# A fused Mamba-2 and windowed-attention layer on 8 cores: a pair's x transposed and weighted one place earlier, one transpose of B issued three slots earlier

## The chip, the cores and the metric

One Trainium2 chip (trn2), eight cores, no communication between them. The metric is the device time of the slowest core, in microseconds (us). Before the change: 1694.93 us, median of three runs (1692.17 to 1696.14).

## The reference

The layer maps x (4 x 8192 x 1024, float32) to an output of the same shape. After an RMSNorm one projection gives the columns of two branches:

```
h = rms_norm(x);  z, xbc, dt, q, k, v, ga = split(h @ w_in)
xbc = silu(conv5(xbc));  xs, B, C = split(xbc)        # 16 heads x 64, 2 groups x 128 states
y = ssd(xs, dt_f, A_f, B, C) + reversed(ssd(reversed ...)) + d_skip * xs    # chunks of 128
y_ssd  = rms_norm(y * silu(z))
o      = windowed attention of q, k, v: 16 heads on 4 KV heads, window 128, bias, sink
y_attn = rms_norm(o * silu(ga))
out = rms_norm(x + concat(y_ssd, y_attn) @ w_out)
```

Inside `ssd` each chunk adds B^T (decay * dt * x) to a state of 16 heads x 64 x 128, which is handed on from chunk to chunk.

## The kernel before, in words

Each core owns 32 tiles of 128 tokens (half a sequence; odd cores get theirs reversed). A backward part runs over 64 tiles in pairs, from the far end of the sequence to the near end: steps t = 0 to 32. A forward part then runs over the 32 owned tiles. The core's own pairs are those of t = 16 to 31. This text is about the near steps, t = 18 to 31, and the last step, t = 32, which projects nothing and finishes the last two pairs.

A step's order is written out by hand, for each engine, in slots (13 in a near step, 21 in the last). In a near step PE does in slot 0 the projection unit k, in slots 1 and 2 the units v0 and v1, in slots 3 to 8 the units x4, x0, x1, x2, x3, x5 and in slots 9 to 12 q0 to q3 (`pe_unit`, L587 and L620). From slot 1 on each slot begins with the score matmuls of one head pair (`pe_qk`, L749), and many have a weighted sum P V of four heads (`pe_pv`, L771) at their end. After the slots come six convolutions (L655), with four more score matmuls between them, while ACT loads the Silu table (L957) and empties the banks (L920).

Beside that a step t carries the state work of pair c = t - 2, first for tile u = 1, then for u = 0. For one tile: PE transposes x into PSUM (`pe_xT`, L684 to 697: eight transposes, L696); DVE weights it into XXd (`dv_XX`, L1157); PE multiplies B of the tile with XXd, one matmul for each half g (`pe_st`, L705), into one and the same PSUM bank, so the second waits until DVE has added the first to the state (`dv_Sadd`, L1169: the state addition); POOL copies and decays the state (`po_S`, L1351 and L1353). In the code `owned(t)` gives the pairs with the slot s0 at which their work begins. For a near step s0 = 0: transposes in slots 1 and 4, behind the slot's unit; weighting in slots 2 and 5; state matmuls in slots 2, 3, 5 and 6; additions in slots 3, 4, 6 and 7. The last step does this for pair 30 from slot 0 and for pair 31 from slot 7.

On DVE a slot goes in this order: reciprocal (`dv_rd`), state work, scaling of an attention output (`dv_o`), bias and minima of a head pair's scores (`dv_max`, L1183, two instructions; they wait until ACT has read the buffer LG that they write), and last the cast of the slot's unit (KTz L1083, v0 and v1 L1092, xpad L1065, QT L1072). ACT turns the minima's result into P with exponentials (`ac_p`, L933).

B reaches SBUF transposed, by a DMA transpose for each tile that SP issues (`sp_Bt`, L486 to 490). For pairs up to 30 this is done at the end of the step before. For pair 31 it is in slot 7 of the last step, both tiles together. SP's queue is strictly in order. In the last step it also carries the transposes of P (`ptslot`, L542: one each in slots 1, 2, 3, 5, 7, ... 17), the stores of xbc, o and S, the transpose and store of the decays (L532, L536), and the first loads of the forward part (`sp_early`, L1480 on: weights wzg, the constants Rr, hTc, xbc, S). `nst(c, u)` counts the state matmuls that stand ahead of pair c's tile u.

Of the kernel before, what the change touches and what calls it, by code (L numbers as in the profile page):

```python
# [27 lines left out]
def _build(NTH):  # L28
    NT = 2 * NTH
    NS = NTH  # L30
# [224 lines left out]
    def own(t):  # L255
        return t >= NF
# [193 lines left out]
    def nst(c, u=1):  # L450

        return 2 * c if not own(c) else 2 * NF + 4 * (c - NF) + 2 * (1 - u)
# [30 lines left out]
        sp.wait_ge(s_wc[k % 6], k // 6 + 1)  # L483
        sp.dma_start(out=dst, in_=wst[kk % 4][:]).then_inc(s_ws[kk % 4], 16)

    def sp_Bt(c):  # L486
        for u in (1, 0):
            sp.wait_ge(*freed(c, "c4"))
            sp.wait_ge(s_st, nst(c))
            sp.dma_start_transpose(out=Bt[u][:], in_=flat(xbcT[c % 2][:, u, 8:10, :])).then_inc(s_Bt[u], 16)  # L490

    def sp_xst(c):
# [6 lines left out]
    def sp_backward():  # L499
        sp.dma_start(out=cf[:], in_=cf_d).then_inc(s_cf, 16)  # L500
        sp_x(0)
        sp.dma_start(out=cb[:], in_=cb_d).then_inc(s_cb, 16)
        for k in range(6):
            sp_weight(k)
        sp_hT(0, 0)
        sp_hT(0, 1)
        sp_x(1)
        for k in range(6, W0):
            sp_weight(k)
        sp_hT(1, 0)  # L510
        sp_hT(1, 1)
        sp_x(2)
        sp.dma_start(out=Rr[1][3:67].rearrange("p d h s -> p (d h s)"), in_=sel_d).then_inc(s_sel, 16)
        sp.dma_start(out=cvb[:], in_=cvb_d).then_inc(s_cvb, 16)
        sp.dma_start(out=biasQ[:].rearrange("p a b -> p (a b)"), in_=bq_d).then_inc(s_bq, 16)
        for t in range(NS + 1):
            c = t - 2
            if c >= 0 and own(c):
                sp_xst(c)
            if t < NS and own(t):  # L520
                sp.wait_ge(s_hst, 32 * (t - NF))
                for u in range(2):
                    sp.wait_ge(s_hT[u], 16 * (t + 1))
                    sp.dma_start(out=hT_d[tile_of(t, u)], in_=flat(hT[t % 3][:, u])).then_inc(s_hst, 16)
            for k in list(wrange(t))[:6]:
                sp_weight(k)
            for s in range(nslots(t) + 1):
                J = t - 1 - NF
                if 0 <= J < NF and s == 3:
                    sp.wait_ge(s_wp, 4 * (J + 1))  # L530
                    sp.wait_ge(s_cst, 16 * J)
                    sp.dma_start_transpose(out=Wt[:], in_=flat(Wp[:])).then_inc(s_wT, 16)  # L532
                if 0 <= J < NF and s == 9:
                    i0 = tile_of(t - 1, 0)
                    sp.wait_ge(s_wT, 16 * (J + 1))
                    sp.dma_start(out=cs_d[i0:i0 + 2].rearrange("u p d s -> p u d s"),  # L536
                                 in_=Wt[:].rearrange("p (u d) s -> p u d s", u=2)).then_inc(s_cst, 16)
                for g in ptslot(t, s):
                    sp.wait_ge(s_pe, 4 * (g + 1))
                    if g >= 3:  # L540
                        sp.wait_ge(s_pv, g - 2)
                    sp.dma_start_transpose(out=pT[g % 3][:], in_=flat(P4[g % 3][:])).then_inc(s_pT[g % 3], 16)  # L542
                for m in stslot(t, s):
                    i = NTH - 1 - m
                    sp.wait_ge(s_o, 2 * (m + 1))
                    sp.dma_start(out=o_d[i], in_=flat(ob[m % 2][:])).then_inc(s_od[m % 2], 16)
                for cc, s0 in owned(t):
                    if s - s0 in (3, 6):
                        u = 1 if s - s0 == 3 else 0
                        n = 2 * (cc - NF) + 1 - u  # L550
                        sp.wait_ge(s_Sc, n + 1)
                        sp.dma_start(out=S_d[tile_of(cc, u)], in_=Sbf[n % 2][:]).then_inc(s_Sd[n % 2], 16)
                if s == (6 if t < NF - 1 else 10) and t + 2 < NS:
                    sp_hT(t + 2, 0)
                if s == (6 if t < NF - 1 else 12) and t + 2 < NS:
                    sp_hT(t + 2, 1)
                if t < NF - 1 and s == 7:
                    sp_x(t + 3)
                if t == NS:
                    if s == 2:  # L560
                        sp_xst(NS - 1)
                    if s == 7:
                        sp_Bt(NS - 1)
                    sp_early(10 + s)
            for k in wrange(t):
                if k not in list(wrange(t))[:6]:
                    sp_weight(k)
                if k - 4 >= W1 and k - 4 in wrange(t):
                    sp_wstore(k - 4)
            for k in list(wrange(t))[-4:]:  # L570
                if k >= W1:
                    sp_wstore(k)
            if 1 <= t < NS:
                sp_Bt(t - 1)
            if t >= NF - 1 and t + 3 < NS:
                sp_x(t + 3)
            if t == NS - 1:
                for n in range(10):
                    sp_early(n)
# [228 lines left out]
    def pe_backward():  # L808
# [7 lines left out]
        for t in range(NF - 1, NS + 1):  # L816
            pu = dict(punits(t))
            c = t - 2
            for s in range(nslots(t)):
                for q in qslot(t, s):  # L820
                    pe_qk(q)
                if s in pu:
                    pe_unit(t, pu[s])
                for cc, s0 in owned(t):
                    if 1 <= s - s0 <= 6:
                        u = 1 if s - s0 <= 3 else 0
                        if s - s0 in (1, 4):
                            pe_xT(cc, u)
                        else:
                            pe_st(cc, u, (s - s0 - 2) % 3)  # L830
                if c == NF - 1:
                    if s in (1, 3):
                        pe_xTf(c, 1 if s == 1 else 0)
                    if s in (5, 6):
                        pe_stf(c, s - 5)
                elif 0 <= c < NF - 1:
                    if s in (1, 2):
                        pe_xTf(c, 2 - s)
                    if s in (4, 5):
                        pe_stf(c, s - 4)  # L840
                if s == 8 and t < NS:
                    pe_cs(t)
                if t == NS and 16 <= s <= 19:
                    pe_z(0, s - 16)
                if s == 0:
                    pe.wait_ge(s_cf2[3], convs_on(lastconv(t), 3))
                for g in pvslot(t, s):
                    pe_pv(g)
            if t < NS:
                pe_convs(t)  # L850
            if t == NS - 1:
                pe_convs(NS)
# [377 lines left out]
    def dv_backward():  # L1230
# [22 lines left out]
        for t in range(NF - 1, NS + 1):  # L1253
            pu = dict(punits(t))
            c = t - 2
            for s in range(nslots(t)):
                for H in oslot(t, s):
                    dv_rd(H)
                for cc, s0 in owned(t):
                    if s - s0 == 2:  # L1260
                        dv_XX(cc, 1)
                    if s - s0 in (3, 4):
                        dv_Sadd(cc, 1, s - s0 - 3)
# [866 lines left out]
```

## Time and profile before

| | |
|---|---|
| median of three runs | 1694.93 us |
| the profiled execution, device time | 1699.27 us |
| its span on the slowest core (core 5), first to last instruction | 1698.2 us |
| spans of all cores | 1679.1 to 1698.2 us |
| mean granted TensorE clock, core 5 | 0.963 |
| busy share of the span: PE, DVE, ACT, POOL | 87%, 72%, 69%, 39% |
| chain that ended last: PE, issue, DVE, ACT, DMA, SP's queue | 50%, 12%, 11%, 9%, 9%, 7% |
| the stretch of t = 18 to 32 | about 415 to 1055 us |
| one near step | about 41 us |

How to read it: all spans, waits and rows are of core 5 in one profiled execution, and times in rows count from the start of its span. PE is TensorE's matmuls, DVE VectorE, ACT ScalarE, POOL GpSimd; SPq is SyncE's queue, whose pieces are DMA issues. A row of a timeline has its start, its duration, the engine, the line, the output and inputs, the count of instructions merged into it, and in brackets the idle time ahead of it with what released it ("issue": nothing that the profile shows). Ends of matmuls are modelled. Idle times under 0.15 us are not marked. A wait for several semaphores is put down to the one that came last.

### The profile page before, as it was taken

The numbers are of one execution on the slowest core, as the hardware profiler recorded it, in microseconds if no ns is written. First come the engines' busy times: TensorE is split into PE (matmuls) and PEld (weight loads), VectorE is DVE, ScalarE is ACT, GpSimd is POOL, SyncE is SP. The second block draws the span as 40 slices with busy tenths as digits, with TensorE's granted clock in tenths as the row PEclk, the third lists the DMA queues.
The fourth block names the chain that finished last, engine by engine and source line by source line (L and its number), as shares of the span: only waits on it lengthen the run. The fifth ranks groups of instructions, "written<-read, shape, count | busy, mean of one in ns | idle before, by whom it ended". The sixth has DMA issues, their size and how long they took to land.

```text
span 1698.2 us, 53275 instructions; the slowest of 8 cores (1679.1 to 1698.2 us)
## 1 busy us (share of the span) xinstructions
PE 1481.4 (87%) x15728; PEld 1011.1 (60%) x15728; DVE 1221.4 (72%) x2961; ACT 1167.2 (69%) x2633; POOL 661.0 (39%) x838
## 2 busy tenths in 40 slices
PE   0698888889989999999999975899999999999996
PEld 0477667777767777777777752444444444444443
DVE  2467666438867787877787765787878888788884
ACT  4476666648878888888887773566666666666664
POOL 2011100001222222222222222477777777777775
PEclk9699999999999999999999986999999999999998
DMA  8789997348988999899988799877667776677663
GB/s 231 205 207 263 249 278 171 79 94 154 188 194 192 197 191 199 202 192 197 199 201 176 156 207 217 224 180 167 175 169 188 182 175 176 167 187 180 181 168 99
DMA packets 489060, 316.62 MB, mean 186 GB/s; under 512 B 417712, under 2 KB 424208, under 8 KB 488080
## 3 DMA queue, kind: packets, MB, share of 16 engines
q1 hardware_dynamic: 488784, 313.22, 79.0%
q8 instruction: 139, 2.28, 0.6%
q14 instruction: 137, 1.12, 0.2%
HBM read 139.60 MB, written 72.88 MB: 125 GB/s over the span
## 4 chain that ended last, share of the span: by engine, by line
PE 50%; issue 12%; DVE 11%; ACT 9%; DMA 9%; SPq 7%; POOL 1%; DVEq 1%; ACTq 0%; POOLq 0%
PE PJ L587 16%; PE PJ L1593 8%; PE PJ L1611 7%; PE QP L749 4%; DMA xf<-x 3%; PE QP L1652 3%; SPq L471 3%; DVE Lt L1806 2%; ACT P L933 2%; PE PX L655 2%; PE QP L1639 2%; PE PX L771 2%; DMA stg<-w_in 1%; DVE LG L1183 1%; DVE CBm L1796 1%
## 5 line engine op out<-in xcount | busy, mean ns | idle before, releaser
L587 PE MATMUL PJ<-hT,w_sb 128*128 128x256 bf16 x4128 | 501.3, 277 | 23.5 <-DVE xpad L1065 9.5
L587 PEld LDWEIGHTS PJ<-hT,w_sb 128*128 128x128 bf16 x4128 | 401.7, 99 | 92.2 <-issue 33.3
L1183 DVE CUSTOM_DVE_ANT_0 LG<-QP,biasQ_sb,nsk 128x384 f32<-128x384 f32 (+1 forms) x512 | 288.7, 607 | 95.0 <-PE QP L749 90.0
L933 ACT ACTIVATE P<-LG,nm 128x384 bf16<-128x384 f32 (+1 forms) x512 | 306.1, 599 | 67.3 <-DVE nm L1183 48.9
L1593 PE MATMUL PJ<-wzg,hTc 128*128 128x512 bf16 x1024 | 244.8, 382 | 0.6 <-DMA hTc<-hTs 0.6
L1611 PE MATMUL PJ<-wo,catT 128*128 128x512 bf16 x1024 | 242.7, 381 | 0.7 <-DMA catT<-catbf 0.6
L1806 DVE SCALAR_TENSOR_TENSOR Lt<-QP,CBm 128x512 bf16<-128x512 f32 x256 | 175.5, 685 | 59.6 <-ACT QP L1715 51.4
L1593 PEld LDWEIGHTS PJ<-wzg,hTc 128*128 128x128 bf16 x1024 | 98.1, 98 | 115.6 <-issue 10.2
L1611 PEld LDWEIGHTS PJ<-wo,catT 128*128 128x128 bf16 x1024 | 98.8, 98 | 113.5 <-issue 4.0
L749 PE MATMUL QP<-KTz,QT 128*128 128x384 bf16 (+2 forms) x672 | 128.1, 300 | 37.8 <-ACT xbcT L920 31.5
L1715 ACT ACTIVATE QP<-QP 128x512 f32<-128x512 f32 x256 | 149.0, 583 | 17.0 <-PE QP L1652 16.9
L1358 POOL TENSOR_TENSOR rsx<-rsx,cf 128x2 f32<-128x2 f32 x32 | 22.1, 690 | 312.0 <-DVE rsx L1056 312.0
L1319 POOL TENSOR_TENSOR sn<-nm,cf 128x8 f32<-128x8 f32 x64 | 12.8, 200 | 288.9 <-DVE nm L1183 288.9
L1652 PE MATMUL QP<-Rr,Wc 67*128 67x512 bf16 x256 | 98.9, 387 | 28.6 <-DVE Lt L1806 28.0
L1936 POOL TENSOR_TENSOR y<-y,zs 128x512 f32<-128x512 f32 x64 | 74.1, 1157 | 101.0 <-DVE y L1844 101.0
L1710 ACT ACTIVATE th<-PJ 128x512 f32<-128x512 f32 x128 | 75.0, 586 | 51.9 <-PE PJ L1593 51.9
L1939 POOL TENSOR_TENSOR smc<-smc,cf 128x1 f32<-128x1 f32 x128 | 70.1, 548 | 75.1 <-DVE smc L1867 33.1
L933 ACT ACTIVATION_READ_ACCUMULATOR P<-LG,nm 128x1 f32 x512 | 95.9, 187 | 0.0
L1745 ACT ACTIVATE jkf<-xr 128x1024 bf16<-128x1024 f32 x32 | 33.8, 1057 | 88.5 <-DVE xr L1861 88.5
L749 PEld LDWEIGHTS QP<-KTz,QT 128*128 128x128 bf16 x672 | 54.6, 100 | 60.5 <-issue 51.5
L866 ACT ACTIVATE jkb<-xf 128x1024 bf16<-128x1024 f32 x64 | 67.2, 1050 | 33.9 <-DMA xf<-x 33.8
L1669 PEld LDWEIGHTS PX<-xB,Lt 128*128 128x128 bf16 x1024 | 62.7, 99 | 46.0 <-issue 2.4
(165 smaller groups left out, 2983.0 us busy)
## 6 DMA issues: line engine op xcount, KB each, us to landing
xf<-x SPq DMA_DIRECT2D x64, 512.0 KB, 5.7
xr<-x SPq DMA_DIRECT2D x32, 512.0 KB, 4.7
os<-ob SPq DMA_DIRECT2D x31, 512.0 KB, 3.6
oc<-os SPq DMA_DIRECT2D x31, 512.0 KB, 5.7
out<-fin SPq DMA_DIRECT2D x31, 512.0 KB, 3.4
stg<-w_in SPq DMA_DIRECT2D x24, 512.0 KB, 6.4
xbcs<-xbcT SPq DMA_DIRECT2D x32, 384.0 KB, 5.4
xbc<-xbcs SPq DMA_DIRECT2D x32, 384.0 KB, 4.2
```

The source lines that it names most:

```text
L587: m = pe.matmul(out[:, c * 256:(c + 1) * 256].rearrange("p (a b) -> p a b", a=2), w_sb[:, kc, col + c * 128:col + (c + 1) * 128], hT[t % 3 ...
L749: m = pe.matmul(bk[par][:, o * 128:(o + n) * 128], QT[t % 2][:, i % 2, j, :], KTz[:, par, j // 4, s0 * 128:(s0 + n) * 128], start=o == b0, ...
L933: ac.activation(P4[g % 3][:, (q % 2) * 2 + par, c0:384], LG[q % 4][:, par, c0:384], AF.Exp, scale=-1.0, bias=nm[m % 2][:, h:h + 1], accum_ ...
L1183: dv.tensor_tensor_reduce(out=LG[q % 4][:, par, c0:384], in0=QK[2 * (q % 2) + par][:, c0:384], in1=biasQ[:, h, c0:384], scale=-1.0, scalar ...
L1593: m = pe.matmul(zbank(key)[:], hTc[i % 2][:, kc, :], wzg[:, kc, n * 512:(n + 1) * 512], start=kc == 0, stop=True, skip_group_check=True)
L1611: m = pe.matmul(zbank(key)[:], catT[i % 2][:, kc, :], wo[:, kc, hf * 512:(hf + 1) * 512], start=kc == 8, stop=True, skip_group_check=True)
L1652: pe.matmul(LL[k % 2][:], Wc[i % 2][0:67, d, :], Rr[i % 2][0:67, d, 4 * hb:4 * hb + 4, :], start=True, stop=True, skip_group_check=True).t ...
L1710: ac.activation(th[Z % 2][:], zbank(key)[:], AF.Tanh).then_inc(s_th, 1)
L1715: ac.activation(LL[k % 2][:], LL[k % 2][:], AF.Exp).then_inc(s_Le, 1)
L1806: dv.scalar_tensor_tensor(out=Lt[k % 4][:], in0=LL[k % 2][:].rearrange("p (a b) -> p a b", a=4), scalar=BIG, in1=CBm[i % 2][d][:, g:g + 1, ...
L1936: po.tensor_tensor(y, y, zs[i % 2][:, g * 512:(g + 1) * 512], ALU.mult).then_inc(s_yz[g], 1)
L1939: po.tensor_tensor(smc[:, k:k + 1], smc[:, k:k + 1], NH1, ALU.pow).then_inc(sem, 1)
```

## The change

Three edits. On PE, the eight transposes of x for tile u = 1 go from behind slot 1's projection unit to ahead of it (behind the slot's score matmuls). On DVE, the weighting of that tile goes from slot 2 to slot 1, where it stands ahead of the slot's minima. On SP, in the last step, the DMA transpose of B for pair 31's tile u = 1 goes from slot 7 to slot 4; its wait is now for the state matmuls of pair 30's tile u = 1 (which read that buffer last) and no longer for those of both tiles. The transpose for u = 0 stays in slot 7.

```diff
@@ -483,10 +483,10 @@
         sp.wait_ge(s_wc[k % 6], k // 6 + 1)
         sp.dma_start(out=dst, in_=wst[kk % 4][:]).then_inc(s_ws[kk % 4], 16)
 
-    def sp_Bt(c):
-        for u in (1, 0):
+    def sp_Bt(c, us=(1, 0)):
+        for u in us:
             sp.wait_ge(*freed(c, "c4"))
-            sp.wait_ge(s_st, nst(c))
+            sp.wait_ge(s_st, nst(c - 1, 0) if us == (1,) else nst(c))
             sp.dma_start_transpose(out=Bt[u][:], in_=flat(xbcT[c % 2][:, u, 8:10, :])).then_inc(s_Bt[u], 16)
 
     def sp_xst(c):
@@ -559,8 +559,10 @@
                 if t == NS:
                     if s == 2:
                         sp_xst(NS - 1)
+                    if s == 4:
+                        sp_Bt(NS - 1, (1,))
                     if s == 7:
-                        sp_Bt(NS - 1)
+                        sp_Bt(NS - 1, (0,))
                     sp_early(10 + s)
             for k in wrange(t):
                 if k not in list(wrange(t))[:6]:
@@ -819,12 +821,15 @@
             for s in range(nslots(t)):
                 for q in qslot(t, s):
                     pe_qk(q)
+                for cc, s0 in owned(t):
+                    if s - s0 == 1:
+                        pe_xT(cc, 1)
                 if s in pu:
                     pe_unit(t, pu[s])
                 for cc, s0 in owned(t):
-                    if 1 <= s - s0 <= 6:
+                    if 2 <= s - s0 <= 6:
                         u = 1 if s - s0 <= 3 else 0
-                        if s - s0 in (1, 4):
+                        if s - s0 == 4:
                             pe_xT(cc, u)
                         else:
                             pe_st(cc, u, (s - s0 - 2) % 3)
@@ -1257,7 +1262,7 @@
                 for H in oslot(t, s):
                     dv_rd(H)
                 for cc, s0 in owned(t):
-                    if s - s0 == 2:
+                    if s - s0 == 1:
                         dv_XX(cc, 1)
                     if s - s0 in (3, 4):
                         dv_Sadd(cc, 1, s - s0 - 3)
```

## Rows read from the trace of the kernel before

**Rows 1.** Waits of PE, 410 to 1060 us: us in total, times, longest.

```profile
PE QP L749 <- ACT xbcT L920: 31.5, 15, 2.1
PE PX L705 <- DVE XXd L1157: 15.6, 17, 1.9
PE PX L705 <- DMA Bt<-xbcT: 9.4, 1, 9.4
```

**Rows 2.** Timeline of PE in one near step: start us, us, what, [idle before <-releaser].

```profile
669.86 0.49 PE L749 MATMUL QP<-KTz,QT 128*128 128x256 bf16 x4 [0.20 <-issue]
670.18 1.14 PE L620 MATMUL PJ<-w_sb,hT 128*128 128x288 bf16 x8
671.16 0.61 PE L696 MATMUL PX<-cb,xbcT 128*128 128x128 bf16 x8
...
674.48 0.38 PE L705 MATMUL PX<-XXd,Bt 128*128 128x512 bf16 x1 [1.04 <-DVE XXd L1157]
...
675.02 1.91 PE L587 MATMUL PJ<-hT,w_sb 128*128 128x256 bf16 x16
676.88 0.38 PE L705 MATMUL PX<-XXd,Bt 128*128 128x512 bf16 x1
```

**Rows 3.** Timeline of DVE in the same step.

```profile
669.55 1.39 DVE L1083 CAST KTz<-PJ 64x512 bf16<-64x512 f32 x2 [0.98 <-PE PJ L587]
671.25 0.62 DVE L1183 CUSTOM_DVE_ANT_0 LG<-QP,biasQ_sb,nsk 128x384 f32<-128x384 f32 x1 [0.31 <-ACT P L933]
...
672.87 1.17 DVE L1157 TENSOR_TENSOR XXd<-PX,DTD 128x1024 bf16<-128x1024 bf16 x1
...
676.07 0.67 DVE L1169 TENSOR_TENSOR Sst<-Sst,PX 128x512 f32<-128x512 f32 x1
...
680.15 1.21 DVE L1157 TENSOR_TENSOR XXd<-PX,DTD 128x1024 bf16<-128x1024 bf16 x1
```

**Rows 4.** Timeline of PE, another near step, slot 1.

```profile
710.70 0.48 PE L749 MATMUL QP<-KTz,QT 128*128 128x384 bf16 x2 [0.58 <-issue]
```

**Rows 5.** Timeline of POOL in the step of rows 2.

```profile
671.18 1.90 POOL L1353 TENSOR_TENSOR Sst<-Sst,EX 128x1024 f32<-128x1024 f32 x1
```

**Rows 6.** Timeline of ACT at the end of that step.

```profile
699.49 0.60 ACT L907 ACTIVATE QT<-PJ 128x512 bf16<-128x512 f32 x1 [0.33 <-PE PJ L587]
...
701.29 1.28 ACT L957 ACT_TABLE_LOAD   x1
```

**Rows 7.** Waits of PE in the last step, 1001 to 1056 us.

```profile
PE PX L771 <- DMA pT<-P: 4.7, 3, 2.7
PE PX L705 <- DVE XXd L1157: 4.0, 3, 1.9
```

**Rows 8.** Timeline of PE in the last step.

```profile
1011.11 0.58 PE L705 MATMUL PX<-XXd,Bt 128*128 128x512 bf16 x1 [1.46 <-DVE Sst L1169]
...
1031.44 0.59 PE L705 MATMUL PX<-XXd,Bt 128*128 128x512 bf16 x1 [9.38 <-DMA Bt<-xbcT]
```

**Rows 9.** Timeline of DVE in the last step.

```profile
1021.44 1.22 DVE L1157 TENSOR_TENSOR XXd<-PX,DTD 128x1024 bf16<-128x1024 bf16 x1
```

**Rows 10.** Chain of waits, 1000 to 1064 us: start us, us, what.

```profile
1015.44 2.37 SPq L542
...
1027.36 1.59 SPq L490
...
1029.13 1.16 SPq L490
...
1041.45 4.57 DMA pT<-P
```

**Rows 11.** Timeline of ACT in the last step.

```profile
1026.33 0.51 ACT L933 ACTIVATE P<-LG,nm 128x256 bf16<-128x256 f32 x1 [3.73 <-DMA pT<-P]
```

**Rows 12.** Windows, PE: us, PE busy (x), granted clock, DMA share, GB/s.

```profile
1022.50:1031.40 8.90, 0.00 (x0) 0.50 1.07 224
1031.40:1055.30 23.90, 16.13 (x124) 0.79 1.01 204
```


## The prediction

> **What bounds the kernel now.** The change touches only the near steps (t = 18 to 31) and the last step (t = 32), so I read PE's waits over both first. Three matter [rows 1]: 15 waits of 2.10 us at a step's end, while ACT empties the convolution banks; 17 for XXd, 15.6 us in all; one of 9.4 us for Bt. The last step holds three of the 17, with 4.0 us [rows 7], so the 14 near steps hold 11.6 us, 0.83 each. These are what the change goes for, 21 us with the wait for Bt. The question is what waits next when they go.
>
> In a near step [rows 2, 3] PE is the engine that others follow. It reaches the first state matmul (L705) in slot 2 and stands 1.04 us until XXd is weighted; the second, in slot 3, starts at 676.88, after the x4 unit (675.02) and after the first state addition on DVE (676.07 + 0.67 = 676.74). The gap of 0.14 is one hand-over from DVE to PE. It is too short to be marked as a wait, but it is one: the last step, with no unit between, shows the same matmul waiting 1.46 us for the same addition [rows 8]. So PE meets two gates 2.4 us apart, and the change opens only the first.
>
> In the last step the chain of waits [rows 10] runs through SP's queue. From 1015.44 to 1041.45 it consists of 24 issues on SP, 23.35 us together, and 2.3 us of gaps between them, none over 0.35. It has no piece of PE, DVE or ACT in that stretch, though PE stands idle 9.38 us there [rows 8].
>
> **The change, part by part.** (1) PE: the eight transposes of x (L696) go ahead of the v0 unit in slot 1. Nothing is added. They now start where v0 starts, at 670.18 instead of 671.16 [rows 2], and end at 670.18 + 0.61 = 670.79; with a hand-over of 0.14 (estimated equal to that from DVE to PE) the weighting may start at 670.93. v0 ends when the transposes ended before, so PE is at slot 2 at the same time. Their waits are on banks, sums and additions of the step before, all long over; but six wait instructions now stand between four short matmuls and the transposes instead of behind a unit of 0.98 us. The nearest row is the first score matmul of slot 1, with eight waits behind short matmuls: it stands 0.20 us in this step [rows 2] and 0.58 in the worst [rows 4] for no releaser. Six waits behind 0.32 us of matmuls cost less: bounds 0 and 0.58, and I take 0.05, as most of it is covered.
>
> (2) DVE: the weighting (XXd, 1.17 us) goes from slot 2 to slot 1, ahead of the two minima (L1183) and the casts of v0. DVE ends KTz at 669.55 + 1.39 = 670.94 and then stands 0.31 us, until ACT has read a buffer that the minima need [rows 3]. The weighting doesn't need that buffer, so it starts at 670.94, and the minima follow at 672.1, later than their buffer. Between here and the first state addition DVE has the same work in another order, without a gap: 676.07 - 671.25 = 4.82 us from its start to the addition. XXd is ready at 670.94 + 1.17 = 672.11 and the first state matmul no longer waits: its 1.04 us are gone. But the addition comes only 0.31 us earlier, at 675.76, and the second state matmul at 675.76 + 0.67 + 0.14 = 676.57 instead of 676.88. PE would be ready for it at 676.88 - 1.04 = 675.84 and stands there 0.7 us. **Of 1.04 us, 0.31 come back; the rest is a new wait, for DVE's addition.** In a step where the score matmul stands longer, the transposes end later: the gap of slot 1 is 0.20 here, 0.20 to 0.58 over the steps, and 0.30 on average (14 such rows, of which the shortest and the longest are shown), so the usual gain is 0.1 us less, 0.21. Two debits: the 0.05 of (1), and 0.04, since the weighting now runs beside POOL's multiply of the state [rows 5]; the same operation takes 1.21 us in slot 5, where it has such a neighbour, and 1.17 in slot 2 [rows 3]. That leaves 0.12 us a step, 14 x 0.12 = **1.7 us**. Bounds for a step: a gain of 0.31 (all of DVE's gap) and, with a gap of 0.58, 0.21 - 0.04 - 0.58 = -0.41; times 14, from -4.3 to +5.7 us.
>
> What is put behind the weighting: the minima end 1.2 us later than before or less. ACT's exponentials of them have an older backlog first. The x4 unit needs the bank that the casts of v0 free. Minima and casts take less than 672.87 - 671.25 = 1.62 us [rows 3], so it is free by 672.11 + 1.62 = 673.73, and x4 comes at 675.02 - 1.04 = 673.98 at the earliest [rows 2]. That is met narrowly, and a miss costs nothing while the second gate (676.57) ends last.
>
> What is won in slot 3 must get past the end of the step. ACT's last chain there starts from PE's q3 unit, which it waits for (0.33 us), and leads to the table load [rows 6] and to the 2.10 us that stay equal in every step [rows 1]. So a shift of PE moves it all, and I count the gain in full.
>
> (3) PE and DVE in the last step: there are no units, so PE's order is unchanged. The additions follow minima that don't move, and SP sets the end: 0, as explained next.
>
> (4) SP: the transpose Bt[1] (L490, 1.59 us of issue) goes from slot 7 to slot 4. Its new wait is for the state matmuls of the pair before, started at 1011.11 at the latest [rows 8]; SP gets to slot 4 only some us after 1015.44 [rows 10], so nothing stands behind a wait. What is behind it between the slots (two transposes of P, a store of S, three loads of weights and constants, a store of o) comes 1.6 us later, and after Bt[0] the queue is where it was: the sum of issues is the same. PE's wait of 9.38 us shrinks. It ends when XXd does, 1021.44 + 1.22 = 1022.66 [rows 9], or about 1022.7 instead of 1031.44: 8.7 us earlier. But the next weighted sum needs a transposed P that lands at 1026.3 before the change (ACT waited for this landing [rows 11]) and at about 1027.9 after. Bt[0] is issued by 1029.13 + 1.16 = 1030.3 as before [rows 10], and the later transposes of P are issued from SP's queue, the last of its run at 1041.45 [rows 10]. Their exponentials are long done. PE already waits 4.7 us for them before the change [rows 7], and gets there earlier to wait longer. From 1042 on nothing has moved: **0 us**. Bounds: -8.7 (all of it reaches the end) and +1.6 (the delay of the transposes is not made up).
>
> Sum: -1.7. The profiled execution took 1699.27 us (span 1698.2), 4.3 above the median of the three runs; against it the forecast is 1697.6. On the median it is 1694.93 - 1.7 = **1693.2 us**. A difference below 0.2% (3.4 us) can't be told from none here.
>
> **Where the skill says otherwise.** The window of PE's long wait has a granted clock of 0.50, the 1.2 GHz level, and the stretch behind it 0.79 with 16.13 us of busy PE [rows 12]; the pause comes first, the slow matmuls follow. "TensorE: Matmul & The Clock Gate" of the Trainium skill (Part 1) has the same order of cause: the throttled clock is the default and activity releases it. By that rule, without the pause the work behind it would be faster, which is the third rival below. On the long wait itself, "Perfetto Trace Analysis" of the Trainium skill (Optimization Strategies) says that what blocks a waiting matmul engine is what to optimise, which is the first rival; the same page (What "DMA-bound" means) has the case of an issuing engine that is solid with issues as a bound of its own, and that is what the chain shows here.
>
> **The rivals.** *The wait for Bt reaches the end.* If SP's run of issues isn't the bound but only the longest of several paths of like length, whose delays all come from the wait, the last step gets 8.7 us shorter: 1693.2 - 8.7 = 1684.5. For it: the size of the wait, and ACT and DVE idle beside it. Against: 24 issues in one run. Chance 0.13.
>
> *The transposes' waits are exposed (slower).* Place: slot 1, between the score matmul and the transposes. Price: the gap g, up to 0.58 us. It decides from g = 0.17 on (0.21 less 0.04): above it the weighting, and with it the addition, comes later than before. At 0.58 it costs 0.41 x 14 = 5.7 us: 1700.7. For it: the gaps of 0.20 to 0.58 at the neighbouring matmul. Against: that one has more waits and less in front. Chance 0.12, of which 0.06 above 3.4 us.
>
> *The clock.* Without the pause the later PE work of the last step runs at 2.4 GHz. At most 16.13 x (1 - 0.79) = 3.4 us: 1689.8. Against: those matmuls end in waits for P [rows 7], and the idle time only moves. Chance 0.05.
>
> *The first gate is the only one.* All 11.6 us of the near steps come back: 1694.93 - 11.6 = 1683.3. Against: the arithmetic of (2) and the 1.46 us [rows 8]. Chance 0.04.
>
> *It doesn't do what it says.* XXd isn't earlier at all, since the transposes or a busy DVE hold it, and the time stays 1694.9. Chance 0.04.
>
> **How the numbers follow.** My forecast has 0.62; within it a gain above 3.4 us needs 0.24 us a step, which the best steps reach: 0.10 of the 0.62. Faster by over 0.2%: 0.13 + 0.05 + 0.04 + 0.10 = 0.32. Slower: 0.06, and 0.02 for the bound of SP: 0.08. Same: 0.60. The range runs from the first rival, 1684.5 less 0.5 for its rounding, to 1697.5, which is a gap g of 0.35. It leaves out the all-gates case (0.04), the worst of the exposed waits (0.08) and some of the first rival (0.05).
>
> **What would show it.** Right: PE's waits for XXd in the near steps are gone, and waits for the state addition (L1169) of 0.5 to 0.8 us stand at the second state matmul; DVE's gap of 0.31 ahead of the minima is gone; the step's period is 0.1 to 0.3 us shorter. In the last step PE's 9.38 us are split into waits for transposed P and Bt[0], while SP's run of issues and the distance from its first transposed P to PE's last weighted sum stay within 1 us. Wrong: no wait at L705 at all; a gap ahead of L696 with no releaser over 0.17 us; a last step over 3 us shorter.

## The result, and the profile after

The changed kernel takes 1701.88 us (median) against 1692.89 us for the kernel before beside it, 14 executions each. The ratio is 1.0043, with a 95% interval of 1.0022 to 1.0063: **0.43% slower, about 7 us**. (The comparison leaves disturbed executions out, so a ratio and a quotient of medians need not agree.) The forecast was 1693.2 us, no change that can be told, with 0.08 for slower. It was wrong.

The waits of PE from 410 to 1060 us in the changed kernel, as in [rows 1] for before. Its slowest core is core 2, and the changed code moves line numbers: L707 was L705, L698 was L696, L751 was L749.

```profile
PE QP L751 <- ACT xbcT L925: 29.4, 14, 2.1
PE PX L707 <- DVE Sst L1174: 20.7, 16, 2.4
PE PX L773 <- DMA pT<-P: 6.7, 6, 2.4
...
PE PX L698 <- issue: 4.3, 14, 0.4
...
PE PX L707 <- DMA Bt<-xbcT: 3.5, 1, 3.5
...
PE PX L707 <- DVE XXd L1162: 0.8, 1, 0.8
```

The waits for the banks after the convolutions (QP) are much as before (29.4 and 31.5 us), and 6.7 us are for a transposed P. The waits for XXd are gone from the near steps, as forecast (one of 0.8 us is left, in the last step), and so are 6 of the 9.4 us for Bt. In their place stand 20.7 us for the state addition, not the 10 that 14 x 0.7 would give, and 4.3 us ahead of the transposes with no releaser, 14 times: 0.31 each. Such a gap over 0.17 us was what the prediction had named as a sign of being wrong.

The timeline of PE in one near step, beside [rows 2]:

```profile
660.34 0.49 PE L751 MATMUL QP<-KTz,QT 128*128 128x256 bf16 x4 [0.25 <-issue]
661.12 0.61 PE L698 MATMUL PX<-cb,xbcT 128*128 128x128 bf16 x8 [0.29 <-issue]
661.56 1.14 PE L622 MATMUL PJ<-w_sb,hT 128*128 128x288 bf16 x8
...
667.98 0.38 PE L707 MATMUL PX<-XXd,Bt 128*128 128x512 bf16 x1 [1.23 <-DVE Sst L1174]
```

and of DVE in the same step, beside [rows 3]:

```profile
659.98 1.39 DVE L1088 CAST KTz<-PJ 64x512 bf16<-64x512 f32 x2 [1.26 <-PE PJ L589]
661.97 1.22 DVE L1162 TENSOR_TENSOR XXd<-PX,DTD 128x1024 bf16<-128x1024 bf16 x1 [0.60 <-PE PX L698]
663.11 0.61 DVE L1188 CUSTOM_DVE_ANT_0 LG<-QP,biasQ_sb,nsk 128x384 f32<-128x384 f32 x1
...
664.62 0.19 DVE L1197 RECIPROCAL rd<-dn 128x8 f32<-128x8 f32 x1
665.05 0.69 DVE L1208 TENSOR_TENSOR ob<-PX,rd 128x512 f32<-128x512 f32 x1 [0.24 <-DVE rd L1197]
...
667.16 0.68 DVE L1174 TENSOR_TENSOR Sst<-Sst,PX 128x512 f32<-128x512 f32 x1
```

Count from the start of KTz's cast, which is 669.55 before and 659.98 here. The second state matmul comes 7.33 us after it before the change and 8.00 us after it now; the state addition ahead of it 6.52 and 7.18 us. Three things make the 0.66 us. **The weighting starts at 1.99 us**, where the minima used to start at 1.70 (they are the row at 663.11 now, 3.13 behind KTz), 0.29 later: DVE is free at 1.39 and stands 0.60 us for the transposes, which start 0.78 us behind their score matmul; without their waits it is 0.33, as an experiment below shows. These 0.45 us are counted from start to start; the profile marks 0.29 of them as idle, since it counts from the modelled end of the matmul before. **0.32 us are lost behind the reciprocal**: from its start to the scaling that reads it (L1208) it is now 0.43 us, since nothing stands between them. Before, the weighting did (0.11 us from the reciprocal's start to the next operation), and hid it:

```profile
672.76 0.19 DVE L1192 RECIPROCAL rd<-dn 128x8 f32<-128x8 f32 x1
672.87 1.17 DVE L1157 TENSOR_TENSOR XXd<-PX,DTD 128x1024 bf16<-128x1024 bf16 x1
673.96 0.68 DVE L1203 TENSOR_TENSOR ob<-PX,rd 128x512 f32<-128x512 f32 x1
```

The last 0.05 us are the weighting itself, 1.22 us at its new place against 1.17.

A table by stage needs three marks of each core: the first and last cast of KTz (t = 15 and t = 31) and the forward part's first decay matmul. Means over the eight cores of each profile, in us:

| kernel | first to last KTz cast | last KTz cast to first decay matmul |
|---|---|---|
| before | 631.6 (628.9 to 637.8) | 98.1 (96.9 to 99.0) |
| after | 637.9 (635.0 to 640.4) | 99.2 (97.9 to 100.9) |

(In brackets: the lowest and the highest core.) Seven of the eight cores of before lie below 632, and all of after at 635 and more. The parts ahead of these marks (312.1 and 311.5) and behind them (643.3 and 643.0) are the same. So the loss is 6.3 us up to the last cast, with 13 changed near steps in it, and 1.1 us behind, where the fourteenth near step lies (0.7 us by its offset).

### The profile page after: what moved, and what is told of

Same layout as the page of the kernel before. It is cut to its first block, busy times and chain, and to the rows that moved or that the text cites. A ratio compares the mean times of both kernels' runs of the same rounds, so it can differ in the third digit from the quotient of the medians.

```text
span 1695.5 us, 53153 instructions; the slowest of 8 cores (1687.2 to 1695.5 us)
## 1 busy us (share of the span) xinstructions
PE 1463.6 (86%) x15606; PEld 1004.9 (59%) x15728; DVE 1223.2 (72%) x2961; ACT 1167.3 (69%) x2633; POOL 662.5 (39%) x838
## 4 chain that ended last, share of the span: by engine, by line
PE 51%; issue 13%; DVE 11%; ACT 10%; DMA 8%; SPq 5%; DVEq 1%; POOL 1%; ACTq 0%; another core or an unknown queue 0%; POOLq 0%
PE PJ L589 17%; PE PJ L1598 8%; PE PJ L1616 7%; PE QP L751 4%; ACT P L938 3%; PE QP L1657 2%; DVE Lt L1811 2%; PE PX L657 2%; SPq L471 2%; DVE LG L1188 2%; DMA xf<-x 2%; PE PX L773 2%; PE QP L657 2%; DMA stg<-w_in 1%; DMA pT<-P 1%
## 5 line engine op out<-in xcount | busy, mean ns | idle before, releaser
L589 PE MATMUL PJ<-hT,w_sb 128*128 128x256 bf16 x4128 | 497.7, 275 | 22.6 <-ACT xpad L905 10.8
L1616 PE MATMUL PJ<-wo,catT 128*128 128x512 bf16 x992 | 238.4, 380 | 4.2 <-DMA catT<-catbf 2.7
L1616 PEld LDWEIGHTS PJ<-wo,catT 128*128 128x128 bf16 x1024 | 98.6, 98 | 115.1 <-issue 5.2
L751 PE MATMUL QP<-KTz,QT 128*128 128x384 bf16 (+2 forms) x672 | 125.5, 294 | 40.7 <-ACT xbcT L925 31.5
L751 PEld LDWEIGHTS QP<-KTz,QT 128*128 128x128 bf16 x672 | 53.7, 99 | 62.0 <-issue 52.7
```

The lines of the kernel that those rows point to most:

```text
L589: m = pe.matmul(out[:, c * 256:(c + 1) * 256].rearrange("p (a b) -> p a b", a=2), w_sb[:, kc, col + c * 128:col + (c + 1) * 128], hT[t % 3 ...
L751: m = pe.matmul(bk[par][:, o * 128:(o + n) * 128], QT[t % 2][:, i % 2, j, :], KTz[:, par, j // 4, s0 * 128:(s0 + n) * 128], start=o == b0, ...
L1616: m = pe.matmul(zbank(key)[:], catT[i % 2][:, kc, :], wo[:, kc, hf * 512:(hf + 1) * 512], start=kc == 8, stop=True, skip_group_check=True)
```

## The experiments

All offsets in the tables are medians over the 14 near steps of core 1, read from the timelines, in us from the start of the step's KTz cast. "Addition" is the start of the first state addition, "2nd state" that of the second state matmul. The near stage runs from the first to the last KTz cast and the last stage from there to the first decay matmul, both as means of eight cores of one profiled execution.

| kernel | transposes | weighting | addition | 2nd state | near stage | last stage | ratio to before, 95% interval |
|---|---|---|---|---|---|---|---|
| before | 1.68 | 3.33 | 6.52 | 7.34 | 631.6 | 98.1 | |
| after | 1.17 | 2.02 | 7.21 | 8.03 | 637.9 | 99.2 | 1.0043, 1.0022 to 1.0063 |
| near steps alone | 1.18 | 2.03 | 7.24 | 8.06 | 638.1 | 99.2 | 1.0054, 1.0023 to 1.0084 |
| B alone | 1.70 | 3.33 | 6.52 | 7.35 | 631.7 | 98.6 | 1.0000, 0.9977 to 1.0024 |
| PE's edit alone | 1.18 | 3.56 | 6.75 | 7.57 | 632.3 | 98.3 | 1.0011, 0.9984 to 1.0038 |
| waits moved to slot 0 | 1.01 | 1.87 | 7.07 | 7.90 | 636.5 | 100.9 | 1.0029, 1.0005 to 1.0054 |
| without the six waits | 0.71 | 1.57 | 6.76 | 7.59 | 631.6 | 98.9 | 1.0007, 0.9980 to 1.0033 |
| reciprocal earlier | 1.17 | 2.02 | 6.84 | 7.66 | 632.5 | 98.0 | 1.0001, 0.9976 to 1.0025 |
| both | 0.69 | 1.54 | 6.36 | 7.19 | 631.2 | 98.8 | 0.9994, 0.9967 to 1.0020 |
| both, second gate opened | 0.69 | 1.54 | 4.26 | 6.29 | 632.2 | 98.2 | 0.9996, 0.9969 to 1.0023 |

### The parts of the change, one at a time

The near steps alone: the changed kernel with SP as before.

```diff
     def sp_Bt(c):
         for u in (1, 0):
...
             sp.wait_ge(s_st, nst(c))
...
                     if s == 7:
                         sp_Bt(NS - 1)
```

> The change without its edit on SP (transposes and weighting early, B as before). Theory A (the whole loss lies in the near steps: transposes exposed behind their waits, reciprocal no longer hidden): 0.3 to 0.6% slower than before, about +7 to +9 us, the distance from the first to the last KTz cast about 638 us against 631 before, and the last step equal to before within 1 us. Rival B (the early transpose of B upsets SP's queue and carries part of the loss): under 0.2% slower. My forecast on record would have had 0.1% faster.

Measured: 1.0054, near stage 638.1. The whole loss is here.

B alone: the kernel before with the changed `sp_Bt` and its two calls.

> The edit on SP alone (B's first transpose in slot 4 of the last step, the near steps as before). Theory A (SP's queue sets the end of the last step, the moved issue only changes which wait PE has): same time, within 0.1% of before, PE's wait of 9.4 us for B shrinks to under 4 us and waits for transposed P grow. Rival B (moving it costs or gains at the end of the step): more than 1.5 us of change from the last KTz cast to the forward part's first decay matmul (98 us before).

Measured: 1.0000, the last stage 98.6 against 98.1. The waits of PE in the last step, 990 to 1060 us, against [rows 7] and the 9.38 us of [rows 8]:

```profile
PE PX L773 <- DMA pT<-P: 8.9, 5, 3.0
PE PX L707 <- DVE XXd L1159: 3.0, 3, 1.4
PE PX L707 <- DMA Bt<-xbcT: 2.9, 1, 2.9
```

6.5 us less for Bt, 4.2 us more for P, XXd 3.0 against 4.0, and the end where it was.

PE's edit alone: the transposes ahead of v0, the weighting in slot 2.

> Only PE's edit: transposes ahead of the v0 unit, the weighting in slot 2 as before. Theory A (the exposed waits cost PE 0.45 us a step, but PE has 0.83 us of waiting for XXd right behind, which covers them, and DVE's order is the old one): same as before within 0.1%, the gap of 0.3 us ahead of the transposes there, PE's wait for XXd about 0.4 to 0.5 us a step. Rival B (the exposure is paid in full): 14 x 0.45 = 6 us slower, 0.35%.

Measured: 1.0011, so no difference that can be told, but not for the reason given. The weighting is 0.23 us later than before (3.56, 3.33), and with it the addition. PE's exposed 0.45 us push the v0 unit back, which now ends after slot 1's minima, and DVE's cast of it, which stands in front of the weighting, waits for it (0.13 to 0.23 us in the first six near steps of core 1; none before the change). The expectation had looked at PE's own slack only.

### The exposed waits

First the six waits went to slot 0, behind the k unit.

```diff
                 if s in pu:
                     pe_unit(t, pu[s])
+                for cc, s0 in owned(t):
+                    if s == 0 and s0 == 0:
+                        pe_xT_waits(cc, 1)
```

> The change, with the six waits that stand ahead of the early transposes moved to slot 0, behind the k unit. Theory A (the waits' issue is what delays the transposes by 0.45 us): the gap ahead of the transposes is gone, the weighting starts about 0.4 us earlier (1.55 to 1.65 us after KTz starts, against 1.99), and 14 x 0.4 = 5 to 6 us come back, so about +1 to +4 us against before (0.1 to 0.2% slower), since the exposed reciprocal (0.3 us a step) stays. Rival B (the transposes are late for another reason than their waits, such as the PSUM bank or the order of score matmuls): as the change, 0.4% slower.

Measured: 1.0029. The gap ahead of the transposes is gone (no such wait is left in the view), but the waits cost their time in slot 0: the score matmul starts at 0.69 us instead of 0.36, so the weighting gains 0.15 us and not 0.4. That supports the cause, but moving the waits isn't a cure. The last stage was 1.7 us longer than in the changed kernel; why, stays open.

Then the six waits were left out in the near steps. Each repeats a count for which PE has waited before: the four convolution counts and those of `s_dd` and `s_Sa` are met by the waits of the k unit, the first score matmul, the end of slot 0 and the convolutions before.

```diff
-    def pe_xT(c, u):
-        if u == 1:
+    def pe_xT(c, u, waits=True):
+        if u == 1 and waits:
...
-        pe.wait_ge(s_Sa, nst(c, u))
+        if waits:
+            pe.wait_ge(s_Sa, nst(c, u))
...
-                        pe_xT(cc, 1)
+                        pe_xT(cc, 1, t == NS)
```

> The change without the six wait instructions ahead of the early transposes in the near steps (each repeats a wait for the same count that PE has passed earlier in the step or in the convolutions before it). Theory A (issuing six waits behind four short matmuls costs 0.45 us a step): the transposes follow the score matmul at 0.33 us instead of 0.78, the weighting starts 1.55 us after KTz's cast starts instead of 1.99, and 14 x 0.45 = 6 us come back: 0.05 to 0.15% slower than before instead of 0.4 to 0.5. Rival B (waits are cheap, the gap comes with the first transpose itself, as its identity operand or bank): as the change.

Measured: 1.0007. The timeline of PE in one near step:

```profile
699.07 0.48 PE L752 MATMUL QP<-KTz,QT 128*128 128x384 bf16 x2 [0.37 <-issue]
699.39 0.61 PE L699 MATMUL PX<-cb,xbcT 128*128 128x128 bf16 x8
```

The transposes follow at 0.32 us, without a gap. The weighting starts at 1.57, 0.45 us earlier, and the addition is 0.45 us earlier too. The rival falls: nothing else about the transposes had changed.

### The reciprocal

```diff
                 for cc, s0 in owned(t):
                     if s - s0 == 1:
                         dv_XX(cc, 1)
+                for H in oslot(t, 2) if early and s == 1 else []:
+                    dv_rd(H)
```

(`early` holds in the near steps, where slot 2 no longer has it.)

> The change, with the reciprocal of slot 2 moved to slot 1 behind the weighting, so that two minima and two casts stand between it and the scaling that reads it. Theory A (part of the loss is that the weighting no longer stands between reciprocal and scaling): the 0.24 us wait for the reciprocal is gone, the state addition starts 0.3 us earlier (6.9 us after KTz instead of 7.18), 14 x 0.3 = 4 us come back: 0.2% slower than before. Rival B (the addition isn't what the step waits for): as the change.

Measured: 1.0001. The timeline of DVE in one near step:

```profile
705.27 0.19 DVE L1197 RECIPROCAL rd<-dn 128x8 f32<-128x8 f32 x1
...
706.74 0.18 DVE L1098 TENSOR_TENSOR tsm<-PJ,cf 128x32 f32<-128x32 f32 x1
706.84 0.68 DVE L1208 TENSOR_TENSOR ob<-PX,rd 128x512 f32<-128x512 f32 x1
```

The scaling follows the cast without a gap, 1.57 us behind the reciprocal's start, and the addition is at 6.84 instead of 7.21.

> Both of these. Theory A (the two add up, since they lie on the same path to the state addition): the addition starts about 6.4 us after KTz, 0.1 us earlier than before the change (6.52), and the time is 1 to 2 us under that before, which is what my prediction had: same. A sum of less than 1.5 us under e5 and e6 apart would say that another wait takes over.

Measured: 0.9994, the addition at 6.36, 0.16 us earlier than before the change. 0.45 and 0.37 of the single runs make 0.82; together they give 0.85. **The two account for the whole loss at the gate**, and what is left there is the gain of 0.1 to 0.2 us a step that the prediction had. It is too small to be told in the time. In the time the two don't add up: either repair alone already brings the near stage back to that of before (631.6 and 632.5 against 631.6). Where the rest goes is told under the second gate.

### The second gate

This is built on the kernel with both repairs. In near steps PE does the first state matmul ahead of the v1 unit and no longer behind it; DVE does the first addition in slot 2 ahead of its minima and no longer in slot 3; the scaling of slot 2 goes behind the cast of v1.

```diff
+                    if s == 2 and s0 == 0 and t < NS:
+                        pe_st(cc, 1, 0)
                 if s in pu:
                     pe_unit(t, pu[s])
                 for cc, s0 in owned(t):
-                    if 2 <= s - s0 <= 6:
+                    if 2 <= s - s0 <= 6 and not (s == 2 and t < NS):
...
-                    if s - s0 in (3, 4):
+                    if early and s == 2:
+                        dv_Sadd(cc, 1, 0)
+                    if s - s0 == 4 or s - s0 == 3 and not early:
                         dv_Sadd(cc, 1, s - s0 - 3)
...
-                for H in oslot(t, s):
+                for H in oslot(t, s) if not (early and s == 2) else []:
                     dv_o(H)
...
+                for H in oslot(t, s) if early and s == 2 else []:
+                    dv_o(H)
```

> Both, and the second gate opened too: PE's first state matmul ahead of the v1 unit, its addition on DVE ahead of slot 2's minima, and the scaling of slot 2 behind v1's cast. Theory A (the addition in slot 3 is what PE waits for, as the second gate): the waits at both state matmuls go, PE gains 0.4 to 0.75 us a step against before, 5 to 10 us: 0.3 to 0.6% faster. Rival B (DVE's total work in slots 1 to 4 is the bound, so a wait of the same length appears at the score matmuls or at the x0 unit): within 0.15% of e7.

Measured: 0.9996. The gate opens, the second state matmul is at 6.29, 1.05 us earlier than before, and no time is won. Where it goes, in the step t = 25 of each kernel (KTz at 709.88 before, 699.58 here). Before the change:

```profile
720.83 1.22 DVE L1157 TENSOR_TENSOR XXd<-PX,DTD 128x1024 bf16<-128x1024 bf16 x1
...
725.36 0.38 PE L705 MATMUL PX<-XXd,Bt 128*128 128x512 bf16 x1
```

The timeline of DVE here:

```profile
699.58 1.39 DVE L1091 CAST KTz<-PJ 64x512 bf16<-64x512 f32 x2 [1.11 <-PE PJ L589]
701.46 1.23 DVE L1165 TENSOR_TENSOR XXd<-PX,DTD 128x1024 bf16<-128x1024 bf16 x1 [0.49 <-issue]
...
704.17 0.68 DVE L1177 TENSOR_TENSOR Sst<-Sst,PX 128x512 f32<-128x512 f32 x1
...
710.36 1.22 DVE L1165 TENSOR_TENSOR XXd<-PX,DTD 128x1024 bf16<-128x1024 bf16 x1
```

The weighting (701.46) and the addition (704.17) are early, 1.88 and 4.59 us behind KTz, but DVE comes to the second tile's weighting 10.78 us behind KTz, against 10.95 before. The medians over 14 steps and eight cores are 10.45 and 10.60, and 10.45 with both repairs alone: for the second tile the opened gate brings nothing. And on PE:

```profile
706.20 0.38 PE L708 MATMUL PX<-XXd,Bt 128*128 128x512 bf16 x1
...
708.91 0.61 PE L699 MATMUL PX<-cb,xbcT 128*128 128x128 bf16 x8 [0.26 <-DVE Sst L1177]
...
711.83 0.38 PE L708 MATMUL PX<-XXd,Bt 128*128 128x512 bf16 x1
...
714.52 0.38 PE L708 MATMUL PX<-XXd,Bt 128*128 128x512 bf16 x1
```

The second tile's transposes (708.91) still wait for DVE, and the last state matmul of the step, at 714.52, is 14.94 us after KTz; in the same step before the change it was 15.48. So 1.05 us at the gate are 0.54 us at the end of the state work (medians 15.14 and 14.60), and at the first convolution they are 0.17 us: DVE's total work in slots 1 to 5 is the next bound.

The rest is in the granted clock. Over the near stage, mean of eight cores, it is 0.985 before and 0.978 here, and PE's busy time 568.3 and 573.3 us for the same matmuls. All of this lies at the end of the steps. The table has means over the 13 steps t = 18 to 30 and eight cores of each profile, in us, split at the step's first convolution (L655 before the change):

| kernel | KTz cast to first convolution | from there to the next KTz cast | granted clock there | steps with a stretch at 1.2 GHz, of 104 |
|---|---|---|---|---|
| before | 30.03 | 11.03 | 0.954 | 33 |
| after | 30.59 | 10.98 | 0.967 | 24 |
| PE's edit alone | 30.24 | 10.86 | 0.976 | 17 |
| without the six waits | 30.20 | 10.88 | 0.976 | 17 |
| reciprocal earlier | 30.27 | 10.82 | 0.982 | 13 |
| both | 29.96 | 11.16 | 0.939 | 44 |
| both, second gate opened | 29.86 | 11.27 | 0.925 | 54 |

Up to the first convolution the granted clock is 1.00 in every row. Behind it there are two kinds of steps: most take about 10.6 us at 2.4 GHz throughout; the others take about 11.8 us and have one stretch at 1.2 GHz, which begins as PE comes out of its 2.10 us wait for ACT or up to 1.8 us later. Four kernels with near steps equal to before (B alone and the three runs of SP's queue) have 35, 42, 36 and 37 such steps, so 54 and 13 to 24 lie outside the spread and 44 hardly. The second gate wins 0.17 us up to the convolutions and loses 0.24 behind them. What decides whether a step has such a stretch was not tested.

### SP's queue in the last step

Base is B alone. The four loads of constants (Rr) in slots 6 to 9 became one, eight and sixteen loads of the same bytes.

With one load, in the first of the four places (the kernel with sixteen has W = 4096 // 16 and four loads in each place; what PE waits for is counted accordingly):

```diff
         elif n < 20:
-            k = n - 16
-            sp.dma_start(out=Rr[0][3:67].rearrange("p d h s -> p (d h s)")[:, k * 1024:(k + 1) * 1024],
-                         in_=sel_d[:, k * 1024:(k + 1) * 1024]).then_inc(s_sel, 16)
+            W = 4096 // 1
+            for k in range((n - 16) * 1 // 4, (n - 15) * 1 // 4) if 1 >= 4 else [0] if n == 16 else []:
+                sp.dma_start(out=Rr[0][3:67].rearrange("p d h s -> p (d h s)")[:, k * W:(k + 1) * W],
+                             in_=sel_d[:, k * W:(k + 1) * W]).then_inc(s_sel, 16)
...
-            pe.wait_ge(s_sel, 80)
+            pe.wait_ge(s_sel, 32)
```

> The edit on SP alone, and the four loads of constants (Rr) that SP issues in slots 6 to 9 of the last step made one load of the same bytes: three issues fewer. Theory A (SP's run of issues sets the end of the last step): 3 x 0.6 us of issue go, and the distance from the last KTz cast to the forward part's first decay matmul shrinks from 98.4 by 1 to 2 us. Rival B (the DMA engines' bytes set it, or a path through PE): within 0.5 us of 98.4.

> The same loads as eight, half as long each: four issues more for the same bytes. Theory A: 4 x 0.5 = 2 us longer, about 100.4. Rival B: within 0.5 us of 98.4.

> The same loads as sixteen: twelve issues more for the same bytes, at 0.4 to 0.5 us each. Theory A: 5 to 6 us longer, 103 to 105, with PE's wait for B small and its waits for transposed P larger. Rival B: within 1 us of 98.4.

| loads | last stage, mean of eight cores | range | ratio, 95% interval |
|---|---|---|---|
| 1 | 96.0 | 95.1 to 97.1 | 1.0008, 0.9973 to 1.0043 |
| 4 (B alone) | 98.6 | 96.8 to 101.1 | 1.0000, 0.9977 to 1.0024 |
| 8 | 99.8 | 98.6 to 101.3 | 1.0017, 1.0001 to 1.0033 |
| 16 | 104.1 | 103.3 to 104.7 | 1.0024, 1.0006 to 1.0042 |

From one load to sixteen there are 15 issues more and 8.1 us: 0.54 us each on average (0.87, 0.30 and 0.54 between neighbouring rows), near what an issue takes (0.58 to 0.70 us, mean of eight cores, over the four kernels). The timeline of SP's queue with sixteen:

```profile
1015.33 3.17 SPq L1498 DMA_DIRECT2D Rr<-sel  x4
1018.67 1.45 SPq L542 DMA_TRANSPOSE pT<-P  x1
...
1022.84 5.03 SPq L1498 DMA_DIRECT2D Rr<-sel  x8
...
1028.67 1.30 SPq L542 DMA_TRANSPOSE pT<-P  x1
```

Eight issues take 5.03 us, 0.63 each, and the transpose of P waits behind them. The bytes are the same in all four, but cut into smaller pieces, so the transfers might have become slower. They have not: with 1, 4, 8 and 16 loads the last transpose of P is issued 88.6, 91.1, 92.3 and 96.7 us behind the last KTz cast, and from issue to landing a transpose of P in this stage takes 4.9, 4.8, 4.7 and 4.5 us (means over eight cores). It is the issuing, not the data, that sets the end of this stage. The ratios of one and four can't be told from 1; those of eight and sixteen lie just above it.

The last run put all of it together: both repairs, Rr as one load, and the sixteen loads of weights (wzg) as eight of twice the size.

> The version that the runs so far point to: the change without the repeated waits and with the reciprocal moved (as e7), the four constant loads as one (as e9), and the sixteen weight loads of sp_early as eight of twice the size. Theory A (issues on SP set the last step's end, the near steps are as before the change): the near stage as before (631 us), the last stage 96.0 less 3 x 0.5 us for the weight loads in slots 0 to 5, about 94.5 against 98.3 before; in all 0.2 to 0.3% faster than before. Rival B (larger loads take as long to issue as two): 96.

Measured: 0.9989, 0.9968 to 1.0010; near stage 631.4, last stage 96.8 (95.1 to 98.1). The last stage is 1.3 us shorter than before, and no shorter than with one load of Rr alone (96.0): from the larger loads of weights no gain is to be seen, where 1.5 us was expected. Why they bring nothing was not tested. The time can't be told from that of the kernel before. No version tried beats the kernel before by more than the measurement can show.

## Why the prediction was wrong

**What held.** The first gate is opened and the second state matmul is the next one, waiting for the addition. The near steps' waits for XXd are gone. The early transpose of B is worth nothing: PE's wait was split, and SP's issues set the end, which the three runs of SP's queue now show. Its bound of +1.6 us, a delay of P that isn't made up, may have some truth in it. In the changed kernel the chain of waits in the last step leaves SP's queue once for other engines, where before it had no such piece [rows 10]:

```profile
1014.31 1.17 SPq L490
...
1016.25 5.46 DMA pT<-P
...
1021.85 0.80 PE PX L773 x12
...
1026.30 0.69 ACT P L938 x3
...
1027.11 2.16 SPq L542
```

Behind the early transpose of B (L490) a transposed P lands at 1021.7, and the chain runs from it through PE, DVE and ACT back to SP. The delay that the early issue gives to P is thus on a path about as long as SP's own, and B alone has 0.5 us more in the last stage than before, which is within the spread of the cores.

**What failed: part (1) of the sum, the price of the six waits.** The gap g was put at 0.05 us, "as most of it is covered"; it is 0.45 us (transposes at 0.78 behind the score matmul, 0.33 without the waits). The bounds of 0 and 0.58 held it, and the rival that ends slower had the right place, price and turning point (0.17 us), with a chance of 0.12. The value was argued from the cover in front and not taken from the nearest row, whose eight waits stand 0.20 to 0.58 us behind twelve short matmuls. By that row alone six waits could have been 0.15 or more (0.20 x 6 / 8) and up to 0.44. The row was also read too low: its idle time counts from a modelled end, but the sum counts from start to start. The score matmul of slot 2 starts 0.35 us behind the weighted sum ahead of it, with no idle time marked; the one with eight waits starts 0.72 us behind, so they cost about 0.37 us in that step and not 0.20:

```profile
669.14 0.51 PE L771 MATMUL PX<-Vr,pT 128*128 128x64 bf16 x12
669.86 0.49 PE L749 MATMUL QP<-KTz,QT 128*128 128x256 bf16 x4 [0.20 <-issue]
...
671.61 0.51 PE L771 MATMUL PX<-Vr,pT 128*128 128x64 bf16 x12
671.96 0.49 PE L749 MATMUL QP<-KTz,QT 128*128 128x256 bf16 x4
```

With it came a hand-over from PE to DVE of 0.24 us (661.12 + 0.61 = 661.73 to 661.97), taken as 0.14 from the other direction.

**What failed: part (2), "the same work in another order, without a gap".** Of the moved weighting only its own duration was priced. What it had covered in slot 2, the 0.32 us between reciprocal and scaling, was put at nothing, with no look at what would stand there.

Put right, the sum is: -0.12 as forecast, +0.40 for the waits, +0.10 for the hand-over, +0.32 for the reciprocal, together +0.70 us a step; measured at the addition, 7.21 - 6.52 = +0.69. Times 14 that is 9.7 us, and the marks show about 7. By the table under the second gate, of the 0.69 us at the addition 0.56 are left at the first convolution: PE's waits for transposed P, t = 18 to 30, fall from 2.6 to 0.6 us, mean of eight cores, or 0.15 us a step. Behind the first convolution 0.05 us more come back, at a granted clock of 0.967 against 0.954. That leaves 0.51 us a step. The same holds for the repairs: without the six waits the addition is 0.24 us later than before and the first convolution 0.17, but the stretch behind it is 0.15 shorter, and the near stage is equal.

**The clock.** The rival was that with the pause gone the later work of the last step runs at 2.4 GHz. The pause shrank to 2.9 us in B alone, but PE's other waits grew, and over the last stage the mean granted clock is 0.81 in both kernels (mean of eight cores). The stage did not get shorter either: there the end isn't PE's. By "TensorE: Matmul & The Clock Gate" of the Trainium skill (Part 1) it is activity that releases the clock. In the last step no run here puts that to the test: of the 52 us that begin 45 us behind the last KTz cast, PE is idle for 22.6 us before and 20.5 in B alone (means of eight cores), so its activity hardly changed.

The predicted range ended at 1697.5 us, with g = 0.35. It left out what the slower rival could cost at its own upper bound. The mechanism at the gate was right. What missed is the size of one term (the waits, 0.05 for 0.45, with the hand-over, 0.14 for 0.24) and one term that was left out (the reciprocal, 0.32), in a sum that was small, 1.7 us, beside its bounds of -4.3 and +5.7.

## What to carry to other kernels

When an operation is moved earlier, price two things beside it: the wait instructions that move with it, if short instructions and not a long unit stand in front of them, and what the operation covered at its old place, such as a result that its neighbour needs at once. Waits that repeat an earlier count of the same engine are not free: leave them out before moving them. And a long wait in a profile says little about what its end is worth: ask which queue runs without a gap beside it, and count its issues.

## What the runs showed of the hardware

- Six wait instructions on PE between four short matmuls and eight transposes cost 0.45 us, 0.075 us each, though every count had long been reached. Behind twelve short matmuls, in slot 0, they pushed the next matmul by 0.33 us.
- On DVE a reader of a small result started 0.43 us after the start of the reciprocal (0.19 us long) that made it, 0.24 us of it idle; with other operations between, there was no gap.
- A hand-over from PE's transposes to DVE took 0.24 us, one from DVE's addition to PE's matmul 0.14.
- On SP each further load of the same constants, from one load of 4096 columns to sixteen of 256, made the stage 0.54 us longer, while the time from issue to landing of a transpose fell from 4.9 to 4.5 us. The mean share of the DMA engines was over 1.0 before the change [rows 12], and 0.82 from 1005 to 1045 us with sixteen loads.
- Two kernels with the same matmuls in the near stage differed by 5 us of PE busy time in 632, at a granted clock of 0.985 and 0.978. The low clock stands in one place: in 33 of 104 steps of one kernel and 54 of the other a wait of 2.10 us is followed by a stretch at 1.2 GHz, and such a step is about 1.1 us longer.
